# Splitting 15 of the 32 plain value panels of the mixed stage into high and low parts (one core)

**Profiler page.** The page is one execution under the profiler, slowest core; times in us unless marked ns, Lnnn a source line. Parts: engine busy times, 40 slices in busy tenths (PEclk is TensorE's granted clock), DMA queues, the critical chain, the costliest instruction groups (busy, mean ns, idle before and its releaser), DMA issues.

```text
span 3129.3 us, 59725 instructions
## 1 busy us (share of the span) xinstructions
PE 3029.5 (97%) x20206; PEld 2896.2 (93%) x20208; DVE 2309.3 (74%) x4211; ACT 1073.3 (34%) x1952; POOL 1229.5 (39%) x822
## 2 busy tenths in 40 slices
PE   7999999899999999999989999999999999999998
PEld 6999999899999999889979999998999999998897
DVE  5389663488988567988855995436889876699887
ACT  3333442345533232123333344333455332311332
POOL 1343222358820334445424332133688014344542
PEclk8999999999999999999999999999999999999999
DMA  5477622335763899999935775132358449999996
GB/s 225 151 242 251 218 95 92 104 108 174 284 222 126 323 354 366 370 354 419 386 121 187 246 260 173 58 134 88 132 194 318 153 164 364 360 353 370 386 416 260
DMA packets 164125, 750.91 MB, mean 240 GB/s; under 512 B 18208, under 2 KB 22688, under 8 KB 122016
## 3 DMA queue, kind: packets, MB, share of 16 engines
q1 hardware_dynamic: 119520, 467.98, 41.5%
q0 software_dynamic: 36864, 268.45, 22.0%
q10 hardware_dynamic: 7616, 12.98, 1.3%
HBM read 745.68 MB, written 3.67 MB: 239 GB/s over the span
## 4 chain that ended last, share of the span: by engine, by line
PE 76%; DVE 11%; issue 5%; ACT 3%; DMA 2%; POOL 1%; DVEq 1%; SPq 0%; ACTq 0%; POOLq 0%
PE bank L591 16%; PE bank L584 16%; PE bank L585 16%; PE bank L851 14%; DVE rowbuf L1724 3%; DVE acc L1718 2%; PE bank L870 2%; PE bank L871 2%; PE bank L867 2%; ACT split_hi L413 2%; DVE hot L1772 1%; DVE split_lo L418 1%; PE bank L843 1%; DMA raw<-panels 1%; DVE eq L1764 1%
## 5 line engine op out<-in xcount | busy, mean ns | idle before, releaser
L584 PE MATMUL bank<-h_hi,split_hi 128*128 128x256 f32 (+1 forms) x3648 | 1059.5, 312 | 7.9 <-ACT act_t L1147 7.8
L585 PE MATMUL bank<-h_lo,split_hi 128*128 128x256 f32 (+1 forms) x3648 | 1038.1, 306 | 0.0
L418 POOL TENSOR_TENSOR split_lo<-raw,split_hi 128x1024 fp32r<-128x1024 f32 x256 | 648.2, 2534 | 879.6 <-ACT split_hi L413 878.3
L413 ACT ACTIVATE split_hi<-raw 128x1024 fp32r<-128x1024 f32 x512 | 542.9, 1061 | 1162.0 <-PE bank L591 910.1
L584 PEld LDWEIGHTS bank<-h_hi,split_hi 128*128 128x128 f32 x3648 | 694.6, 190 | 13.6 <-ACT act_t L1147 10.7
L585 PEld LDWEIGHTS bank<-h_lo,split_hi 128*128 128x128 f32 x3648 | 694.5, 190 | 1.5
L418 DVE TENSOR_TENSOR split_lo<-raw,split_hi 128x1024 fp32r<-128x1024 f32 x256 | 319.6, 1249 | 408.8 <-ACT split_hi L413 408.6
L591 PE MATMUL bank<-h_hi,split_lo 128*128 128x256 f32 (+1 forms) x3648 | 597.7, 306 | 4.1 <-POOL split_lo L418 4.1
L851 PE MATMUL bank<-act_t,raw 128*128 (+1 forms) x2560 | 582.9, 381 | 0.0
L591 PEld LDWEIGHTS bank<-h_hi,split_lo 128*128 128x128 f32 x3648 | 544.1, 190 | 5.9 <-POOL split_lo L418 5.9
L851 PEld LDWEIGHTS bank<-act_t,raw 128*128 128x128 f32 x2560 | 476.2, 191 | 58.6 <-issue 0.2
(11 more groups left out here) (212 smaller groups left out, 3481.1 us busy)
## 6 DMA issues: line engine op xcount, KB each, us to landing
raw<-panels SPq DMA_DIRECT2D x640, 512.0 KB, 4.1
mod_raw<-mod_panels SPq DMA_DIRECT2D x96, 512.0 KB, 4.3
act_t<-closing SPq DMA_DIRECT2D x32, 1024.0 KB, 8.9
raw<-closing SPq DMA_DIRECT2D x32, 1024.0 KB, 8.9
raw<-mod_panels SPq DMA_DIRECT2D x8, 512.0 KB, 10.1
first_cols<-mod_panels SPq DMA_DIRECT2D x8, 512.0 KB, 12.3
bias<-bias_in ACTq DMA_DIRECT2D x16, 256.0 KB, 2.7
rowbuf<-rows,row_ring POOLq DMA_INDIRECT x256, 9.0
```

The costliest lines, as they stand in the source:

```text
L413: nc.scalar.activation(col(split_hi, s % 2, D), col(raw, slot, D), ACT.Copy).then_inc(hi_ready[s], 1)
L418: eng.tensor_tensor(col(split_lo, s % 2, D), col(raw, slot, D), col(split_hi, s % 2, D).bitcast(F32), ALU.subtract).then_inc(lo_ready[s], 1)
L584: mm(out, w_hi, rhs(rhs_hi, kk), start=(kk == 0), stop=False)
L585: mm(out, w_hi, rhs(rhs_lo, kk), start=False, stop=False)
```

**Timings so far.**

| what | before |
| --- | --- |
| time, median of 3 (range) | 3128.95 us (3126.4 to 3132.26) |
| the profiled execution: its own time, its span | 3131.07 us, 3129.3 us |
| TensorE busy (matmul), share of the span | 3029.5 us, 97% |
| VectorE, ScalarE, GpSimd busy | 74%, 34%, 39% |
| low split of a 128x1024 panel: on GpSimd, on VectorE | 2534 ns, 1249 ns (mean of one) |
| high split of a 128x1024 panel on ScalarE | 1061 ns (mean of one) |
| plain 128x256 value matmul, L851, x2560 + x512 | 582.9 + 120.6 us busy |
| the mixed stage of the first layer | from about 1017 us to about 1220 us |
| median time of a panel load, issue to landing, from 1100 to 1140 us | 5.3 us |

**Task.**

```
...
def one_block(args):
    xb, ib, gb = args
    ub = jnp.take(peer_u, ib, axis=0).astype(jnp.float32)
    a = jnp.einsum('tkd,td->tk', ub, xb.astype(jnp.float32))
    a = jax.nn.gelu(a, approximate=False) * gb
    vb = jnp.take(peer_v, ib, axis=0).astype(jnp.float32)
    return jnp.einsum('tk,tkd->td', a, vb).astype(xb.dtype)
...
```

**Modification.** In each odd step of the mixed stage but the last (15 of the 32 in a layer) the value panel and its activations are split. ScalarE copies the activations into `a_hi` and the panel into `v_hi`, VectorE makes `a_lo`, GpSimd makes `v_lo`, and TensorE then does 24 fp32r matmuls in the place of 8 float32 matmuls. The four tiles lie where the one-hot buffers of the other stages lie. The GpSimd work stands in its order between the gathers of the rows, and the ScalarE copies stand ahead of the GELU of the step before. The last turn of the TensorE loop is unrolled.

```diff
@@ -108,6 +108,7 @@
 PLAIN_ROWS = EARLY_ROWS + HALF + 6
 LAST_ROWS = PLAIN_ROWS + HALF
 assert PLAIN_ROWS % RING == 0
+SPLIT_V = HALF // 2 - 1
 ROW = 2 * D
 AHEAD = RING - 1
 assert 2 * HALF == CHUNK and GROUPS - PLAIN_G == HALF_G
@@ -206,6 +207,11 @@
     eq1, o = place("eq1", o, 2 * BATCH * CHUNK, F16)
     hot1, o = place("hot1", o, 2 * BATCH * PARTS * CHUNK, F16)
     assert eq_end <= o
+    v_hi, at = place("v_hi", eq_end - 2 * 2 * HK * TOPK, D, F32R)
+    v_lo, at = place("v_lo", at, D, F32R)
+    a_hi, at = place("a_hi", at, TD, F32R)
+    a_lo, at = place("a_lo", at, TD, F32R)
+    assert at <= o
     route_t, o = place("route_t", o, 2 * TD, F16)
     gate_t, o = place("gate_t", o, PARTS * TD, F16)
     gate_f, o = place("gate_f", o, TD)
@@ -321,6 +327,10 @@
     gelu_ready = sem("gelu_ready")
     acts_gated = sem("acts_gated")
     v_used = sem("v_used")
+    ahi_ready = sem("ahi_ready")
+    alo_ready = sem("alo_ready")
+    vhi_ready = sem("vhi_ready")
+    vlo_ready = sem("vlo_ready")
     htmp_ready = sem("htmp_ready")
     h0_tr = sem("h0_tr")
     h0_ready = sem("h0_ready")
@@ -417,6 +427,10 @@
         eng.wait_ge(hi_ready[s], split_at(l, i, s))
         eng.tensor_tensor(col(split_lo, s % 2, D), col(raw, slot, D), col(split_hi, s % 2, D).bitcast(F32),
                           ALU.subtract).then_inc(lo_ready[s], 1)
+
+    def splits_v(w):
+
+        return w % 2 == 1 and w // 2 < SPLIT_V

     def carry(eng):

@@ -892,9 +906,25 @@
                     scores_u(i + (FIRST["peer"] + EARLY_G), u)
                     build_gates(0, i, u)

-            def mixed(i, u):
+            def outputs_split(n):
+                pe.wait_ge(ahi_ready, l * SPLIT_V + n + 1)
+                pe.wait_ge(vhi_ready, l * SPLIT_V + n + 1)
+                for kk in range(KT):
+                    mm(out_of(kk), col(v_hi, kk, P), a_hi[:, :], start=False, stop=False)
+                pe.wait_ge(alo_ready, l * SPLIT_V + n + 1)
+                for kk in range(KT):
+                    mm(out_of(kk), col(v_hi, kk, P), a_lo[:, :], start=False, stop=False)
+                pe.wait_ge(vlo_ready, l * SPLIT_V + n + 1)
+                for kk in range(KT):
+                    m = mm(out_of(kk), col(v_lo, kk, P), a_hi[:, :], start=False, stop=False)
+                m.then_inc(v_used, 1)
+
+            def mixed(i, u, last=False):
                 scores_u(i + MIXED_G, u)
-                outputs_v(HALF + i * SLOTS + u, *v_seat(l, i, u))
+                if u % 2 and not (last and u == SLOTS - 1):
+                    outputs_split(i * (SLOTS // 2) + u // 2)
+                else:
+                    outputs_v(HALF + i * SLOTS + u, *v_seat(l, i, u))

             scores_u(MIXED_G, 0)
             pe.wait_ge(acts_gated, (l * CHUNKS + 1) * NB + 2)
@@ -904,9 +934,11 @@
             for u in range(1, SLOTS):
                 mixed(0, u)
             carry(pe)
-            with pe.Fori(1, HALF_G) as i:
+            with pe.Fori(1, HALF_G - 1) as i:
                 for u in range(SLOTS):
                     mixed(i, u)
+            for u in range(SLOTS):
+                mixed(HALF_G - 1, u, last=True)

             with pe.Fori(0, HALF_G) as i:
                 for u in range(SLOTS):
@@ -1200,6 +1232,14 @@
                 if w < HALF - 2:
                     split_panel_hi(l, *ahead(i + MIXED_G, u),
                                    at=u_seat(l, i, u + 2) if u < 2 else u_seat(l, i + 1, u - 2))
+                if splits_v(w + 1):
+                    if w == 0:
+                        act.wait_ge(acts_gated, (l * CHUNKS + 1) * NB + 2)
+                    act.wait_ge(v_used, l * V_PLAIN + w + 4)
+                    copy(a_hi[:, :], col(act_t, HALF + w + 1, TD)).then_inc(ahi_ready, 1)
+                    g, slot = v_seat(l, (w + 1) // SLOTS, (w + 1) % SLOTS)
+                    act.wait_ge(panel_loaded[slot], (g + 1) * 16)
+                    copy(v_hi[:, :], col(raw, slot, D)).then_inc(vhi_ready, 1)
                 act.wait_ge(v_used, l * V_PLAIN + w + 5)
                 gelu(i + MIXED_G, u, HALF + w)
             act.wait_ge(gelu_ready, (l + 1) * NK)
@@ -1315,8 +1355,13 @@
                     m = (i - SHARED_G) * 2 + s // 2 + AHEAD
                     gather(m, m % RING)

-            for m in range(EARLY_ROWS + AHEAD, PLAIN_ROWS + AHEAD):
-                gather(m, m % RING)
+            for w in range(HALF):
+                for m in rows_of(w):
+                    gather(m + AHEAD, (m + AHEAD) % RING)
+                if splits_v(w + 1):
+                    slot = v_seat(l, (w + 1) // SLOTS, (w + 1) % SLOTS)[1]
+                    pool.wait_ge(vhi_ready, l * SPLIT_V + w // 2 + 1)
+                    lo(v_lo[:, :], col(raw, slot, D), v_hi[:, :]).then_inc(vlo_ready, 1)
             with pool.Fori(PLAIN_ROWS // RING, HK // RING - 1) as i:
                 for b in range(RING):
                     gather(i * RING + b + AHEAD, (b + AHEAD) % RING)
@@ -1805,6 +1850,10 @@
                 if w < HALF - 2:
                     split_panel_lo(dve, l, *ahead(i + MIXED_G, u),
                                    at=u_seat(l, i, u + 2) if u < 2 else u_seat(l, i + 1, u - 2))
+                if splits_v(w + 1):
+                    dve.wait_ge(ahi_ready, l * SPLIT_V + w // 2 + 1)
+                    V.tensor_tensor(a_lo[:, :], col(act_t, HALF + w + 1, TD), a_hi[:, :].bitcast(F32),
+                                    ALU.subtract).then_inc(alo_ready, 1)

             def plain_turn(i, first=False):
                 for u in range(SLOTS):
@@ -1814,6 +1863,7 @@
                     prompt_row(PLAIN_ROWS // RING + i, u)

             dve.wait_ge(gelu_ready, (l + 1) * NK)
+            dve.wait_ge(v_used, l * V_PLAIN + HALF + 2)
             plain_turn(0, first=True)
             carry(dve)
             with dve.Fori(1, HALF_G) as i:
```

**Effect.** The kernel now needs 2.3% more time.

The changed kernel takes 3201.13 us (3196.79 to 3201.82), the kernel before 3129.89 us in the same comparison: a ratio of 1.0227, 95% interval 1.0211 to 1.0244, so 71 us slower. The forecast was 3117.5 us.

What follows compares the result with a forecast made beforehand. TensorE was taken to bound the mixed stage: 0.58 us saved per split value panel, 17.4 us over 15 panels in two layers, less 6 us for stalls, gives 11.4 us gained and 3117.5 us, range 3109 to 3136.

Steps and rivals of the forecast that it cites:

- What sets the pace, and the gain of the matmuls: Mixed stage: TensorE sets the pace; a split value panel takes 2.88 us instead of 3.46, 17.4 us less over both layers.
- The added work is on engines that "have room": Every second mixed-stage step: about 1.4 us of ScalarE, 2.5 of GpSimd, 0.4 of VectorE added, all with room.
- a split that ScalarE starts 1.4 us before TensorE needs it: Mixed stage: ScalarE waits up to 8.43 us for a score panel, got at 1123.14 us, needed about 1.4 us later.
- The price of the stalls: Mixed stage: 6 us taken off the 17.4 us gain for stalls, leaving 11.4 us.
- The GpSimd split [can hold back] a gather: Mixed stage: GpSimd's split of the value panel can delay a gather of rows; covered by the 6 us for stalls.
- The DMA bound: Mixed stage: DMA already moves 353 to 370 GB/s; steps of 6.05 us want about 370 of some 380.
- The way to the other side: Mixed stage bound by panel-load latency: each split step waits about 1 us, 30 us lost, about 3141 us; slower 0.19.

**Why the prediction was wrong.**

The kernel became 71 us slower (3201.13 against 3129.89 us) where 3117.5 us were forecast. The main cause is the place of the new work in the queues. In step w ScalarE's new copies, for the value panel of step w+1, stand behind the high split of the score panel of step w+2, and ScalarE runs its work in order. It waited up to 8.3 us for that score panel's load, and the copies, needed first, waited with it. VectorE's new subtraction stood behind the low split of the same score panel. With both put ahead of the splits, and nothing else changed, the kernel took 3132.14 us: 69 of the 71 us. Which of the two swaps gives how much was not measured; TensorE's waits in the changed kernel's first mixed stage were 23.4 us for ScalarE's copy and 4.5 us for VectorE's.

- **What sets the pace, and the gain of the matmuls.** The forecast took TensorE as the bound, with 0.58 us saved in each of 30 value panels, 17.4 us, less 6 us for stalls. The bound held and the gain nearly. With the panels split only once in a layer (the wrong panels summed), and all matmuls as in the change, the kernel took 3118.85 us, 10.6 us less than the kernel before. TensorE's busy time in the two mixed stages fell by 14.5 us (404.0 to 389.5), 0.48 us for each panel, and 4 us went into small waits.
- **The added work is on engines that "have room".** This is the step that failed. The sum of their busy time was right and did not matter: with the copies first and the low split on VectorE the kernel with all the splits took 3117.70 us. That this is the forecast time to 0.2 us is luck, since the saving was smaller than forecast and so were the waits. In the first mixed stage of the changed kernel ScalarE was busy for 75.7 of 237.9 us and still late in 12 of 15 split steps. The forecast read a split that ScalarE starts 1.4 us before TensorE needs it, after 8.43 us of waiting, and asked only whether the value panel lands in time, not what stands ahead of its copy. In the changed kernel's trace 2.45 us pass from the start of such a split to the first value matmul, and 2.88 us of value matmuls precede those scores. So the split now had to start about 5.3 us ahead of its scores (an estimate, the sum of the two) where 1.4 us had been left.
- **The price of the stalls.** The forecast took 6 us off in all. In the first mixed stage it was 33.7 us of longer stage plus the 8.7 us that the matmuls were forecast to save: 42.4 us, or 2.8 us for each of 15 split steps. TensorE's idle time there grew by 28.7 us (1.7 to 30.4). Its busy time was 12.4 us more than in the kernel with the copies first and the low split on VectorE (207.5 against 195.0) for the same matmuls, at a granted clock of 0.95 against 1.00.
- **"The GpSimd split [can hold back] a gather".** Named, but priced far too low. GpSimd waits for the late copy, and the gathers behind it go out late. With only the low split moved to VectorE the kernel took 3157.95 us; with GpSimd then waiting for the copy again, but computing nothing, 3204.35 us. So the held gathers are worth 46 us in that order. They grow out of the same late copy: with the copy early, the same wait cost nothing (3117.67 against 3117.70 us). How late gathers come back to TensorE was not isolated. The traces show a DMA share of 0.75 to 0.78 where gathers were held, and 0.84 and 0.91 in the two stages where they were not, with ScalarE late in both.
- **The DMA bound.** The forecast's stalls were to come from a stage that already used 0.93 to 0.96 of the DMA engines, with 370 GB/s wanted of some 380. That scales the lower of its two rates; by the same step the upper one, 370, would have asked for 388. Neither decided: the share fell to 0.76, and the kernels that ran at the faster pace had 0.92 to 0.94 and 354 to 362 GB/s over the stage.
- **The way to the other side.** A wait of 1 us in every split step, 3141 us, with 0.19 for slower: it had the right shape with the wrong origin (a late value panel) and about a third of the size.

**What to carry to other kernels.**

Before a copy is put on an engine with room, look at what stands ahead of it in that engine's queue and what that waits for. Work needed sooner must not stand behind work that waits for a later load, and the idle time of an engine shown as a wait for DMA is not room for it. The same holds for the engine that waits for the copy: what stands behind that wait (here the gathers) is late too. When a stage slows and its DMA share falls, as here from 0.91 to 0.76, look at the order of the queues before the bandwidth.

**What the runs showed of the hardware.**

A VectorE subtraction that meets a GpSimd subtraction is not slowed but held. The 128x256 `a_lo` took 2.58 us from 1116.13 us, beside the GpSimd `v_lo` from 1115.87 to 1118.44 us, and ended 0.27 us after it; alone it takes 0.42 us. The Trainium skill, "SBUF — State Buffer", section "SBUF: two separate sides", says that VectorE with two SBUF inputs and a GpSimd operation that reads SBUF lock a shared pair of ports for a whole instruction, and that the loser "fully blocks". The trace agrees, and it can be either of the two: with the new copies put first, a GpSimd `v_lo` that began 0.03 us behind a VectorE operation of 1.22 us took 3.43 us, where the median of the 15 is 2.49 us.

In the changed kernel GpSimd's 15 splits took more of VectorE's time than doing them there. VectorE was busy for 157.6 and 156.6 us in the two mixed stages, and for 147.9 and 147.2 us with the low split moved to VectorE, at 1.22 us each, and nothing else changed. With the copies put first the same comparison gives 152.2 and 146.7 us against 147.9 and 147.4 us: a loss in one stage and about nothing in the other.

TensorE's granted clock fell after pauses of 1.97 and 1.66 us. From 1105 to 1114 us in the changed kernel it was busy for 8.96 of 9 us at a granted clock of 1.00. From 1113.9 to 1119.0 us it was busy for 1.47 of 5.1 us at 0.81, and from 1116 to 1125 us the granted clock was 0.62, which is a mean over both levels (1.2 and 2.4 GHz). The columns are as in the first fences:

```profile
1113.90:1119.00 5.10, 1.47 (x10) 1.24 (x10) 4.01 (x3) 2.83 (x7) 2.90 (x2) 0.81 0.56 222
```
